# Gate columns made one stage earlier, first weights ahead of the copies, and later requests for four transfers

**Trace summary.** How to read it: one execution, slowest core, us unless ns; L and a number is a source line. 1 busy time by engine, 2 the same in 40 slices (tenths; PEclk the granted TensorE clock), 3 DMA queues, 4 the chain that set the end, 5 groups by cost and what they waited for, 6 DMA issues and landing times.

```text
span 3339.5 us, 40499 instructions
## 1 busy us (share of the span) xinstructions
PE 3233.6 (97%) x15214; PEld 2451.4 (73%) x15214; DVE 1848.5 (55%) x3731; ACT 631.8 (19%) x1365; POOL 160.0 (5%) x306
## 2 busy tenths in 40 slices
PE   7999999999999999999999999999999999999999
PEld 4888865548888888888568885444488887466887
DVE  4887842638877778877354602355288555154100
ACT  2000023421000020000341002445210001254100
POOL 0000000000000000000000100000000000000000
PEclk9999999999999999999999999999999999999999
DMA  7554422115554345543325844111154222321553
GB/s 265 175 170 152 158 70 73 42 48 167 170 164 158 108 155 174 165 156 114 101 66 198 269 150 143 56 51 57 53 162 151 83 88 76 121 85 55 158 152 105
DMA packets 115042, 422.72 MB, mean 127 GB/s; under 512 B 13024, under 2 KB 16224, under 8 KB 112832
## 3 DMA queue, kind: packets, MB, share of 16 engines
q1 hardware_dynamic: 75232, 265.32, 25.2%
q0 software_dynamic: 39360, 154.03, 14.8%
q10 hardware_dynamic: 288, 1.09, 0.1%
HBM read 418.29 MB, written 1.31 MB: 126 GB/s over the span
## 4 chain that ended last, share of the span: by engine, by line
PE 92%; DVE 3%; ACT 3%; issue 1%; DMA 1%; DVEq 0%; ACTq 0%; SPq 0%
PE PS L895 30%; PE PS L947 18%; PE PS L840 11%; PE PS L1389 6%; PE PS L1003 6%; PE PS L1380 3%; PE PS L1324 2%; PE PS L968 2%; PE PS L1242 2%; PE PS L1073 1%; PE PS L1459 1%; PE PS L1180 1%; PE PS L1470 1%; PE PS L753 1%; PE PS L744 1%
## 5 line engine op out<-in xcount | busy, mean ns | idle before, releaser
L840 PE MATMUL PS<-xn,ring 128*128 128x256 f32 (+1 forms) x1504 | 373.5, 409 | 5.2 <-ACT xn L1660 4.7
L840 PEld LDWEIGHTS PS<-xn,ring 128*128 128x128 f32 x1504 | 284.8, 191 | 91.1 <-issue 47.7
L895 PE MATMUL PS<-xn,ring 128*128 128x256 f32 x1312 | 306.1, 387 | 7.1 <-ACT xn L1651 7.1
L895 PEld LDWEIGHTS PS<-xn,ring 128*128 128x128 f32 x1312 | 251.7, 194 | 59.7 <-issue 23.1
L1389 PE MATMUL PS<-xn,arena 128*128 128x512 f32 (+1 forms) x640 | 263.8, 538 | 1.4 <-ACT arena L1883 1.4
L947 PE MATMUL PS<-xn,ring 128*128 128x256 f32 x752 | 223.7, 379 | 0.0
L2172 DVE SCALAR_TENSOR_TENSOR mix<-arena,cond,mix 128x1024 f32<-128x1024 f32 x182 | 222.6, 1277 | 0.0
L947 PE MATMUL PS<-arena,ring 128*128 128x256 f32 x784 | 202.1, 380 | 0.3
L947 PE MATMUL PS<-xn 128*128 128x256 f32 x752 | 193.0, 379 | 0.0
L1003 PE MATMUL PS<-arena,ring 128*128 (+1 forms) x864 | 186.8, 379 | 0.0
L1003 PEld LDWEIGHTS PS<-arena,ring 128*128 128x128 f32 x864 | 164.2, 190 | 22.3
(11 more groups left out here) (324 smaller groups left out, 4891.5 us busy)
## 6 DMA issues: line engine op xcount, KB each, us to landing
ring<-stream SPq DMA_DIRECT2D x500, 512.0 KB, 3.7
arena<-fed_w POOLq DMA_DIRECT2D x200, 512.0 KB, 4.0
arena<-pair_m POOLq DMA_DIRECT2D x8, 1536.0 KB, 6.9
mix<-fed_w POOLq DMA_DIRECT2D x24, 512.0 KB, 4.0
arena<-pair_n POOLq DMA_DIRECT2D x8, 1024.0 KB, 5.4
mix<-gate_sums POOLq DMA_DIRECT2D x32, 256.0 KB, 4.4
mix<-na_bias POOLq DMA_DIRECT2D x8, 512.0 KB, 4.0
h<-xT SPq DMA_DIRECT2D x1, 1024.0 KB, 9.6
```

The lines of the kernel that those rows point to most:

```text
L840: m = pe.matmul(PS[:, bank, 0:tokens], ring[:, s, k * P:(k + 1) * P], xn[:, k, 0:tokens], start=k == 0, stop=k == DC - 1)
L895: m = pe.matmul(out, weights, moving, start=k == 0, stop=k == 3)
```

**Starting point.**

| what | value |
|---|---|
| median of the timed runs | 3336.36 us |
| profiled execution, its span | 3341.57 us, 3339.5 us |
| TensorE (PE) busy, mean granted clock | 97% of the span, 0.988 |
| VectorE (DVE), ScalarE (ACT) busy | 55%, 19% |
| PE in the first of 40 slices (83.5 us each) | 7 tenths busy, 265 GB/s moved |
| constants, parameters, `sgw` | 856 KB, 211 KB, 384 KB |
| `h` | two transfers of 1024 KB, landing 9.6 and 12.1 us after their issue |
| one unit of the ring or of `fed_w` | 512 KB, landing 3.7 and 4.0 us after its issue (median) |
| last four units of the second modulation block | matmuls start at 36.38, 37.66, 38.94 and 40.21 us |
| first instruction that reads a `fed_w` unit | DVE at 69.31 us |
| PE waiting for the guard's exponential | 5.0 us in 2 waits |
| one table load on ACT | 1.28 us |

**Reference program.**

```python
def first_block(x, c, ctx, c_ctx, w_ada, b_ada, g_ffn1, w_ffn1_in, w_ffn1_out, ...):
    h, hc = x, ctx
    sc, scc = jax.nn.silu(c), jax.nn.silu(c_ctx)
    for l in range(DEPTH):
        mod_l = jnp.split((sc @ w_ada[l] + b_ada[l])[:, None, :], ADA_CHUNKS, axis=-1)
        h = ffn_half_step(h, mod_l[0], mod_l[1], mod_l[2], g_ffn1[l], w_ffn1_in[l], w_ffn1_out[l])
        ...  # latent attention (with rope), spatial gating, short convolution, second half step

def second_block(x, c, ctx, ...):
    for l in range(DEPTH):
        h = rmsnorm(x, norm1_g[l]) * (1.0 + sc1) + sh1
        y, yc = token_mixers(h @ w_in[l], hc @ w_in[l], b_gate[l], mlstm_norm_g[l], rpb[l],
                             cos, sin, rows, need_ctx)
        x = x + g1 * (y @ w_out[l])
        ...  # squared-relu MLP

# mLSTM of one head and direction, in the stabilised form
b = jnp.cumsum(fc, axis=-1)                                   # fc = log_sigmoid(forget gate)
d_intra = jnp.where(causal, b[..., :, None] - b[..., None, :] + ic[..., None, :], -jnp.inf)
m_t = jnp.maximum(b + m[..., None], jnp.max(d_intra, axis=-1))
s = jnp.einsum('bhtd,bhsd->bhts', qc, kc) * jnp.exp(d_intra - m_t[..., None])
h = num / jnp.maximum(jnp.abs(qn), jnp.exp(-m_t))[..., None]  # exp(-m_t) is the guard
```

**Modification.** The constants are reordered so that those used at the start (identity, ones, the two selectors: 272 of 1712 columns) come first, and ACT loads only these; GpSimd asks for the rest, and for `sgw`, in the first `down7` stage, and `mix_in` waits for them. The first four `fed_w` units are asked for after the first prepared weights of the first half step (`seven_prep`) and no longer after the first norm's sums. In the second block the guard's exponential, the transposes and the column copies move from `pairs` into `gates`, inside the second mixer's value products. ACT makes the first pair's two sets of weights (`weigh`) before it copies that pair's products, and VectorE adds their masks (`own_weights`) before the first rotation (`rope`).

```diff
@@ -131,13 +131,15 @@
 COLS, N_COLS = param_columns()
 CONSTS = {}
 _off = 0
-for _name, _w in (("ident", P), ("ones", P), ("rot1", P), ("cos1", LAT), ("sin1", LAT),
+for _name, _w in (("ident", P), ("ones", P), ("ada_sel", 8), ("fed_sel", 8),
+                  ("rot1", P), ("cos1", LAT), ("sin1", LAT),
                   ("pick_nope", 64), ("pick_rope", 64), ("pick_pe", 32),
-                  ("rot2", P), ("cos2", LAT), ("sin2", LAT), ("ada_sel", 8),
-                  ("fed_sel", 8)):
+                  ("rot2", P), ("cos2", LAT), ("sin2", LAT)):
     CONSTS[_name] = (_off, _w)
     _off += _w
 N_CONSTS = _off
+
+FIRST_CONSTS = CONSTS["rot1"][0]
 
 
 COUNTED = ("unit", "acc", "evac", "silu", "glu", "out", "h", "sq", "sum", "std", "rstd", "scaled", "nout", "ada",
@@ -374,6 +376,7 @@
         weights_in = [sem(f"weights_in{s}") for s in range(RING)]
         weights_used = sem("weights_used")
         params_in = sem("params_in")
+        consts_in = sem("consts_in")
         x_in = sem("x_in")
         ctx2_in = sem("ctx2_in")
         sgw_in = sem("sgw_in")
@@ -648,16 +651,22 @@
 
         @block.gpsimd
         def _(pool):
-            pool.dma_start(sgw[:, :], sg_w[0]).then_inc(sgw_in, 16)
             for ph in PLAN:
                 if ph.kind in ("up7", "swiglu") and ph.ada:
                     last = PLAN[PLAN.index(ph) - 1]
-                    pool.wait_ge(norm_sum, last.at.sum + 1)
+                    if last.at.nout:
+                        pool.wait_ge(norm_sum, last.at.sum + 1)
+                    else:
+
+                        pool.wait_ge(seven_prep, 1)
                     first = ph.at.fed * DC
                     for u in range(first, first + sum(FED_BESIDE[ph.which, ph.layer]) * DC):
                         if u >= FED_RING:
                             pool.wait_ge(fed_used, u - FED_RING + 1)
                         pool.dma_start(fed_places(u // DC)[1][u % FED_RING], fed_w[u]).then_inc(fed_in[u % FED_RING], 16)
+                if ph.kind == "down7" and not ph.at.h:
+                    pool.dma_start(cst[:, FIRST_CONSTS:], consts[:, FIRST_CONSTS:]).then_inc(consts_in, 16)
+                    pool.dma_start(sgw[:, :], sg_w[0]).then_inc(sgw_in, 16)
                 if ph.kind == "gating" and ph.layer == 1:
 
                     pool.wait_ge(sg_done, ph.at.sg)
@@ -1044,6 +1053,7 @@
                 for j in range(FM_BEFORE):
                     fm(j, ph.tokens if j < QC else TOK)
                 pe.wait_ge(ada_done, q.at.ada)
+                pe.wait_ge(consts_in, 16)
                 norm_sums(q)
                 norm_sums(kv)
                 for t in range(ph.tiles):
@@ -1384,6 +1394,17 @@
                                     m.then_inc(weights_used, 1)
                             if u == 3:
                                 m.then_inc(v_acc, 1)
+                        if (mixer, u) == (1, 1):
+                            gate_columns(ph)
+
+            def gate_columns(ph):
+
+                pe.wait_ge(gate_guard, ph.at.gates + 1)
+                for t in range(4):
+                    for e, g in enumerate((g_m, g_guard)):
+                        m = pe.transpose(PS[:, 0, (2 * t + e) * 64:(2 * t + e + 1) * 64], g[:, t * P:(t + 1) * P],
+                                         ident[0:64, 0:64])
+                m.then_inc(gate_turned, 1)
 
             def pair_product(ph, j, k, bank, tokens, weights):
                 return pe.matmul(PS[:, bank, 0:tokens], pairw[:, weights, k * P:(k + 1) * P], xn[:, k, 0:tokens],
@@ -1425,13 +1446,6 @@
                 tiles, Q0, N0, per = ph.tiles, ph.at.pair, ph.at.pairtile, 2 * ph.tiles
                 pe.wait_ge(v_copied, 8 * ph.at.gates)
                 mlstm_products(ph, 0, 0, 3 * DC)
-
-                pe.wait_ge(gate_guard, ph.at.gates)
-                for t in range(4):
-                    for e, g in enumerate((g_m, g_guard)):
-                        m = pe.transpose(PS[:, 0, (2 * t + e) * 64:(2 * t + e + 1) * 64], g[:, t * P:(t + 1) * P],
-                                         ident[0:64, 0:64])
-                m.then_inc(gate_turned, 1)
 
                 def scores(i, t):
 
@@ -1584,7 +1598,7 @@
                 ins.then_inc(act_chain, 1)
                 act.wait_ge(act_chain, chain[0])
 
-            act.dma_start(cst[:, :], consts).then_inc(params_in, 16)
+            act.dma_start(cst[:, 0:FIRST_CONSTS], consts[:, 0:FIRST_CONSTS]).then_inc(params_in, 16)
             act.dma_start(par[:, :], params).then_inc(params_in, 16)
             act.wait_ge(params_in, 32)
             act.wait_ge(setup_done, 1)
@@ -1881,6 +1895,15 @@
                     for t in range(4):
                         act.wait_ge(v_acc, 8 * G + 4 * mixer + t + 1)
                         act.activation(vall[:, mixer, t, :], PS[:, 4 + t, :], ACT.Copy).then_inc(v_copied, 1)
+                    if mixer == 0:
+                        act.wait_ge(gate_rows, G + 1)
+                        act.activation(g_guard, g_guard, ACT.Exp, scale=-1.0).then_inc(gate_guard, 1)
+                        act.wait_ge(gate_turned, G + 1)
+                        turned = PS[:, 0, :].rearrange("p (t e n) -> p t e n", t=4, e=2)
+                        cols = arena[:, 9, :].rearrange("p (t e n) -> p t e n", t=4, e=2)
+                        act.activation(cols[:, :, 0, :], turned[:, :, 0, :], ACT.Copy, scale=-1.0)\
+                            .then_inc(gate_cols, 1)
+                        act.activation(cols[:, :, 1, :], turned[:, :, 1, :], ACT.Copy).then_inc(gate_cols, 1)
 
             def pairs(ph):
                 tiles, Q0, N0, per, T = ph.tiles, ph.at.pair, ph.at.pairtile, 2 * ph.tiles, ph.tokens
@@ -1904,17 +1927,6 @@
                     n = TOK if j else T
                     act.activation(qkna[:, j, 0:n], PS[:, 3 - j, 0:n], ACT.Copy, scale=1.0 if j else float(HD) ** -0.5)\
                         .then_inc(na_copied, 1)
-
-                for j in range(3):
-                    mlstm_copy(0, j)
-
-                act.wait_ge(gate_rows, G)
-                act.activation(g_guard, g_guard, ACT.Exp, scale=-1.0).then_inc(gate_guard, 1)
-                act.wait_ge(gate_turned, G)
-                turned = PS[:, 0, :].rearrange("p (t e n) -> p t e n", t=4, e=2)
-                cols = arena[:, 9, :].rearrange("p (t e n) -> p t e n", t=4, e=2)
-                act.activation(cols[:, :, 0, :], turned[:, :, 0, :], ACT.Copy, scale=-1.0).then_inc(gate_cols, 1)
-                act.activation(cols[:, :, 1, :], turned[:, :, 1, :], ACT.Copy).then_inc(gate_cols, 1)
 
                 def transposed(i, n, turned_, sem_):
 
@@ -2014,6 +2026,8 @@
                 act.wait_ge(gate_cols, 2 * G)
                 weigh(0, 0)
                 weigh(0, 1)
+                for j in range(3):
+                    mlstm_copy(0, j)
                 with act.Fori(0, HP - 1) as i:
                     iteration(i, False)
                 iteration(HP - 1, True)
@@ -2362,6 +2376,7 @@
 
                 dve.tensor_scalar(gqs[:, :], col("g_queries", l, 0, 2), float(QK) ** -0.5, None, ALU.mult)\
                     .then_inc(query_gain, 1)
+                dve.wait_ge(consts_in, 16)
                 root(q, 0)
                 root(kv, 1)
                 scale(q)
@@ -2667,10 +2682,10 @@
                     dve.wait_ge(na_inverse, i + (Q0 + 1))
                     tt(out_chunk(i, HP), PS[:, 1, 0:T], out_chunk(i, HP), ALU.mult).then_inc(pair_done, 1)
 
-                rope(0)
                 dve.wait_ge(gate_cols, 2 * ph.at.gates)
                 own_weights(0, 0)
                 own_weights(0, 1)
+                rope(0)
                 with dve.Fori(0, HP - 1) as i:
 
                     start = loop(i, 12 + 5 * per)
@@ -2882,8 +2897,8 @@
         for l in range(2)])
 
     rot1, cos1, sin1, rot2, cos2, sin2 = rope_tables()
-    consts = np.concatenate([np.eye(P, dtype=np.float32), np.ones((P, P), np.float32), rot1, cos1, sin1, *head_selectors(),
-                             rot2, cos2, sin2, ada_selector(), fed_selector()], axis=1)
+    consts = np.concatenate([np.eye(P, dtype=np.float32), np.ones((P, P), np.float32), ada_selector(), fed_selector(),
+                             rot1, cos1, sin1, *head_selectors(), rot2, cos2, sin2], axis=1)
     cols = []
     for l in range(2):
         cols += [columns(g_ffn1[l]), columns(g_mix[l]), columns(g_ffn2[l]), columns(g_q_lat[l]),
```

**Estimate beforehand.** TensorE, 97% busy, was taken to carry the kernel, so only shorter idle stretches count: 6.5 us at the start plus 7 at two pair stages, less 1.5 for table reloads, is 12 us, giving 3324.4 us, range 3319.5 to 3329.2.

**After the run.** Run time stayed within half a per cent, down by 0.32%.

| | before | changed |
|---|---|---|
| median | 3340.81 us (20 runs, 3335.68 to 3346.21) | 3329.80 us (20 runs, 3326.28 to 3335.30) |
| ratio | | 0.9968, 95% interval 0.9962 to 0.9974 |
| profiled execution, its span | 3341.57 us, 3339.5 us | 3326.89 us, 3324.6 us |
| mean granted clock in that execution | 0.988 | 0.992 |

The change makes the kernel 11.0 us faster by medians, 8.7 to 12.7 by the interval. The 20 runs of the kernel before hold its first three; their median is 4.45 us above the 3336.36 us of those three.

A forecast was written before the change was run, and what follows sets the result against it.

The forecast's parts named there:

- the base: Whole kernel before the change: time taken as 3336.36 us, from which the forecast took 12 us.
- The start: First loads and weight-ring refills: fewer bytes queued ahead shorten TensorE's idle time by 6.5 us.
- The halves: Start's gain split: 2 us from late constants and `sgw` (at most 2.7), 4.5 us from late `fed_w`.
- the price of the bytes: DMA queue at the start: bytes priced at an estimated 410 GB/s, so 2 MB of `fed_w` is 5.1 us.
- the late `fed_w`: Four units after the start: asked for near 38 us, first read at 69.3 us, so nobody waits.
- The two handovers: From `gates` to `pairs`, both pair stages: 3.5 us less a stage, 7 us for both.
- The scores' 4.3 us: Start of a pair stage: scores start near 2120.7 us and not 2125.06, 4.3 us less.
- what VectorE's chain passes on: Pair stages: VectorE's first weighting moves to about 2122 us, two more than TensorE gains, part of which is passed on.
- The transposes: Eight transposes moved into the gates' stage: they give back 1.1 us of the scores' gain.
- The table loads: ACT in the pairs loop: exponential's table reloaded (1.28 us) in the first iteration, perhaps every pass; 1.5 us lost in all.
- The other side: Reloads in all passes of both loops (7.7 us), queued copies, late `fed_w` delaying the ring 5 us: 3339 us; no separate chance.

The follow-up runs named there:

- the start's part alone: Kernel before with only late requests for most constants, `sgw` and the first four `fed_w` units, nothing changed in `gates` and `pairs`: 3334.23 us, ratio 0.9983.
- that part alone: Changed kernel with all constants, `sgw` and the first `fed_w` units asked for early again, the `gates` and `pairs` changes kept: 3335.33 us, ratio 0.9987.

**Why the prediction was wrong: the base, and terms of the sum that partly cancelled.**

The prediction took 12 us off 3336.36 us and gave 3324.4 us, range 3319.5 to 3329.2. The kernel takes 3329.8 us. The sum was 1 us off; the base was 4.45 us off.

The main cause of the outcome: 6 us come from bytes taken out of the way of the first loads (the start's part alone takes 3334.23 us against 3340.2 us), and 5 us from the two places where `gates` hands over to `pairs` (that part alone takes 3335.33 us). The handovers are worth 10.2 us in the traces, of which table loads inside the loop take back 3.5; with those loads removed the kernel takes 3324.8 us.

- **The base.** The step that failed was to take the median of three runs as the kernel's time to the microsecond and to leave no room for it in the range. With 20 runs the median before is 3340.81 us. Of 27 further runs of the same program, the two with a granted clock of 0.991 took 3335.3 and 3335.7 us and those with 0.988 took 3340.7 to 3342.2. The first three runs were among the quickest; their clocks are not on record. From 3340.81 us the 12 us would have given 3328.8 us.
- **The start, forecast at 6.5 us.** Right within what the traces tell: the first modulation gain, which ends the chain of the start, comes 4.7 to 6.3 us earlier, and this part alone was timed at 6.0 us. The halves were shared out wrongly. Taking 1.1 MB of constants and `sgw` away was put at 2 us and 2.7 at most. ACT squares `h` 2.98 us earlier, and 2.6 to 3.0 of that reach the gain; why it can be more than 2.7 stays open. Taking 2 MB of `fed_w` away was put at 4.5 us and gave 2.1 to 3.35: with those four requests put back alone the gain came at 40.55 us, against 37.20 to 38.46 in the four traces without them. What failed there is the price of the bytes, which holds only for a queue that stays full: it moved 276 GB/s and not 409 while TensorE worked through the first units of the ring. That no one would wait for the late `fed_w` held: they are asked for at 40.53 us, land within 7.5 us of their issue and are first read at 63.22.
- **The two handovers, forecast at 7 us.** Right in kind, too small: 6.28 and 5.64 us less from the first product to the first head's output (`tok`), less 0.83 us each by which the value products are longer, 10.2 us. The scores' 4.3 us came nearly as foreseen (4.56 and 3.88). The mis-sized term is what VectorE's chain passes on. Its first weighting was forecast 6 us earlier and came 6.28 us earlier in the first stage, but only a part of what it gains over TensorE was counted. All of it reaches the output: from the first weighting to the first `tok` it is 5.62 us before and after. In the second stage the weighting came 5.10 us earlier, and another 0.54 us came behind it. The transposes were priced at the 1.1 us that they took behind a wait; among the value products they cost 0.83.
- **The table loads, forecast at 1.5 us.** Too small: 3.5 us in the traces. The prediction saw that the sigmoid now stands last before the loop, but set the load down mostly for the first pass. There it is free, since it runs while ACT waits for TensorE; what costs is that the loop's body carries it into passes two and three of both stages, where the loop comes round with the exponential's table already in place. One exponential of one element ahead of the loop took these loads out.
- **The other side.** The rival of 3339 us had loads in all three passes, first copies queued behind the weights and a ring delayed by late `fed_w`. One of the three came, in two passes of each stage. The copies do not queue: in the first stage the weights are done before 2094.2 us and the first copy is due at 2098.41 us.

The two errors inside the handovers cancel in part: 7 - 1.5 = 5.5 us were predicted, 10.2 - 3.5 = 6.7 us stand in the traces, and 4.9 us were timed (interval 1.3 to 7.3 us). That the sum came within 1 us of the measured 11.0 is in part luck.

The Trainium skill, "ScalarE: Activation LUTs", section "Table sets: the hidden batching unit", advises to batch calls by table set and not by function. The traces agree that a split run costs loads: the exponentials put ahead of the sigmoid split one run of exponentials in two, and each load is 1.28 us long here. They also show what can outweigh it: with the copies, the sigmoid among them, put back ahead of the first weights, the loads left the loop and the kernel was still 3.0 us slower in the trace (3335.27 us timed).

**What to carry to other kernels.**

Look at what the first useful transfer shares the queues with: whatever is read only later (here 720 KB of constants, 384 KB of weights and four units of 512 KB first read at 63 us) can be asked for later. What that gives is at most about its bytes at the measured rate, and less where the transfers behind it wait for something else: here 1.1 MB gave 2.6 to 3.0 us, and 2 MB gave 2.1 to 3.35 and not 5.1. When work is moved ahead of a loop, check which activation table the loop is entered with and which one it comes round with; if they differ, a load can land in the body and be paid in pass after pass, and one tiny activation ahead of the loop takes it out. And give a range room for how far the base itself moves between runs.

**What the runs showed of the hardware.**

**TensorE's clock fell behind stretches in which it mostly waited.** The windows of the handover in the kernel before, the same place in the changed kernel, and in the kernel with the copies ahead of the weights (busy time and, in brackets, instructions of PE, PEld, DVE, ACT and POOL, then granted clock, DMA share and GB/s):

```profile
2112.00:2120.60 8.60, 8.57 (x22) 3.81 (x21) 2.30 (x4) 1.88 (x2) 0.00 (x0) 1.00 0.00 0
2120.60:2125.00 4.40, 1.11 (x8) 0.93 (x8) 0.00 (x0) 3.16 (x5) 0.53 (x1) 0.78 0.68 221
2125.00:2129.00 4.00, 3.94 (x6) 1.00 (x6) 3.44 (x7) 2.58 (x9) 0.00 (x0) 0.50 0.35 151
```

```profile
2112.90:2117.30 4.40, 3.24 (x11) 0.90 (x10) 2.77 (x9) 1.88 (x2) 0.54 (x1) 1.00 0.64 209
2117.30:2119.80 2.50, 2.49 (x15) 1.84 (x16) 2.06 (x8) 0.60 (x1) 0.00 (x0) 1.00 0.63 261
```

```profile
2120.00:2123.60 3.60, 0.10 (x2) 0.00 (x0) 2.77 (x9) 1.96 (x5) 0.00 (x0) 0.82 0.77 324
2123.60:2128.10 4.50, 4.46 (x15) 3.39 (x16) 2.77 (x9) 0.60 (x2) 0.00 (x0) 0.50 0.00 0
```

TensorE was busy 1.11 of 4.40 us and then ran 4 us at 0.50, the lower level of 1.2 GHz; with the copies ahead, 0.10 of 3.60 us and then 4.5 us at 0.50. With 3.24 of 4.40 us busy the clock stayed at 1.00. What the low clock cost differs from place to place. In the kernel before it cost the first head of the first stage nothing, although four score matmuls took 2.08 us and not 1.13: VectorE was waiting for ACT's weights, and the first `tok` came 5.62 us after the first weighting, as in the changed kernel. In the second stage that distance was 6.15 us and not 5.61. With the copies ahead of the weights, in the first stage, it was 7.59 us and not 5.62: there a weighting 2.36 us later made the output 4.33 us later. So a wait can cost more than its length, where TensorE's next matmuls are what the chain waits for.

The Trainium skill, "TensorE: Matmul & The Clock Gate", section "What's actually happening", says that the clock follows how busy TensorE has recently been, with these two levels. These windows agree with it.

**The granted clock moves the time of stretches that no one changed.** From the first `tok` of the last pass to the first product of the second pairs stage, the kernel before took 575.4 us at a clock of 0.98, and the kernel with the start's part alone, which runs the same code there, 570.5 us at 0.99. All seven traces part this way: 575.1 to 576.5 us at 0.98, 570.5 to 573.6 at 0.99. The 4.9 us are nearly half the effect of the whole change, and they are why one profiled span says less than 20 runs a side, and distances inside a stage say more than either.

**A load of 1.28 us does not always cost 1.28 us.** In the first stage a load added 1.2 to 1.4 us to a pass of 62.4 us, in the second 0.6 to a pass of 41.9. The second stage hides part of it behind TensorE: with the loads removed, ACT goes from the last weights to the copy without a wait in the first stage and waits 0.46 us for TensorE in the second, and the wait that the load makes for TensorE is 1.23 us in the first and 0.41 in the second.
